# A hybrid attention decoder layer: head outputs turned one item earlier, second maps scaled one step earlier, the sum of the maps written over the second map

## What was changed

Three things are moved, and the table that gives out the projection work follows them.

- `turn_quad` of quad Q goes from item 4Q+13, step 0, to item 4Q+12, step 2, on PE; `quad_copy` goes from ahead of everything in item 4Q+13 to behind the projection copies of item 4Q+12, ahead of that item's exponents, on ACT. Behind the last item the old places stay.
- `scale_maps` goes from behind step 2 to behind step 1 of the big item, on DVE. `shares` counts its 1.9 us at step 1, and the 0.4 us of `turn_quad` at step 2 of item 4m.
- The sum of the maps is written to P[:, 1] in place of P[:, 0], and the transpose reads P[:, 1]. The exponent of map 0 then waits for the sum of item i-4 (`s_add`), and only that of map 1 waits for its transpose.

```diff
@@ shares
-                v = 2 * (0.23 + 0.00105 * w) + (1.9 if s == 2 and i % 2 == 0 else 0.0)
+                v = 2 * (0.23 + 0.00105 * w) + (1.9 if s == 1 and i % 2 == 0 else 0.0)
...
-            if s == 0 and i % 4 == 1 and 13 <= i < 138:
+            if (i % 4 == 0 and s == 2 and 12 <= i < ND) or (i % 4 == 1 and ND < i < 138):
                 p += 0.4
@@ sync
             e.dma_start_transpose(out=aT[big][(i // 2) % 2][:, 0:n, :],
-                                  in_=Pb[big][(i // 2) % 2][:, 0, 0:n * 128]).then_inc(s_tr[i % 4], 16)
+                                  in_=Pb[big][(i // 2) % 2][:, 1, 0:n * 128]).then_inc(s_tr[i % 4], 16)
@@ pool
-                e.tensor_tensor(out=P[:, 0, 0:w], in0=P[:, 0, 0:w], in1=P[:, 1, 0:w], op=ALU.add).then_inc(s_add, 1)
+                e.tensor_tensor(out=P[:, 1, 0:w], in0=P[:, 0, 0:w], in1=P[:, 1, 0:w], op=ALU.add).then_inc(s_add, 1)
@@ tensor
                     if s == 0 and i >= LAG:
-                        if i % 4 == 1 and i >= 13:
-                            turn_quad((i - 13) // 4)
                         pv(i - LAG)
+                    if s == 2 and i % 4 == 0 and i >= 12:
+                        turn_quad((i - 12) // 4)
@@ scalar
-            if i % 4 == 1 and i >= 13:
+            if i > ND and i % 4 == 1:
                 quad_copy((i - 13) // 4)
             for g in evacs_of(i):
                 evac(g)
+            if i < ND and i % 4 == 0 and i >= 12:
+                quad_copy((i - 12) // 4)
...
-                if i >= 4:
+                if i >= 4 and m == 0:
+                    e.wait_ge(s_add, i - 3)
+                elif i >= 4:
                     e.wait_ge(s_tr[i % 4], 16 * (i // 4))
@@ vector
-                if big == 0 and s == 2 and i >= 2:
+                if big == 0 and s == 1 and i >= 2:
                     scale_maps(i - 2)
```

## The program it belongs to

```python
h = rmsnorm(x, attn_norm_w)
qa, ka, va, qs, ksw, vs = split(h @ w_in)          # 4608 columns
# group A, 8 heads, two causal softmax maps of 64-d queries and keys each
s = q @ k.T * scale - slope[h] * dist              # for map 0 and map 1
a = softmax(s0) - lam * softmax(s1)
oa = rmsnorm(a @ va, subln_w) * (1 - lambda_init)  # 128-d values, per head
# group B, 16 query heads, 4 kv heads, sliding window of 128, learned sinks
ob = softmax([s_window, sink])[..., :-1] @ vs
x = x + concat(oa, ob) @ w_out
h = rmsnorm(x, ffn_norm_w)
x = x + (silu(h @ w_gate) * (h @ w_up)) @ w_down   # 5632 hidden
out = rmsnorm(x, final_norm_w)
```

## Baseline

| what | value |
|---|---|
| median of 3 runs | 3136.87 us |
| the runs | 3125.46, 3136.87, 3452.72 us |
| profiled execution, its time | 3137.72 us |
| its span on the slowest core (core 5) | 3136.4 us |
| spans of the 8 cores | 3104.7 to 3136.4 us |
| PE busy | 2903.2 us, 93% of the span |
| DVE, ACT, POOL busy | 997.8, 829.4, 564.1 us |
| group A, first to last exponent | about 148 to 824 us |

### Profiler output for the unedited kernel

One profiled execution on the slowest core, in us unless ns is written; L12 is line 12 of the kernel. 1 busy time (PEld: TensorE's weight loads), 2 busy tenths in 40 slices (PEclk: granted clock), 3 DMA queues, 4 the chain that ended last, 5 costly groups with the idle time before them and its releaser, 6 DMA issues.

```text
span 3136.4 us, 39827 instructions; the slowest of 8 cores (3104.7 to 3136.4 us)
## 1 busy us (share of the span) xinstructions
PE 2903.2 (93%) x15776; PEld 1389.5 (44%) x15776; DVE 997.8 (32%) x2917; ACT 829.4 (26%) x1907; POOL 564.1 (18%) x480
## 2 busy tenths in 40 slices
PE   4988888888896799799999999999999999999998
PEld 2554444433444344344444444444444444444443
DVE  3467776777478433200100100000111111110003
ACT  3556656656588311000000000000100000000000
POOL 2055554555400000000000000000100000000002
PEclk9999998999997899899999999999999999999999
DMA  9394655554566667585666556667956776666553
GB/s 204 81 96 71 85 78 76 76 80 75 79 106 145 135 190 195 118 103 74 81 81 81 70 74 131 115 127 115 166 96 102 115 113 94 129 96 133 80 80 114
DMA packets 544473, 334.14 MB, mean 107 GB/s; under 512 B 271136, under 2 KB 523168, under 8 KB 533664
## 3 DMA queue, kind: packets, MB, share of 16 engines
q0 software_dynamic: 299696, 165.69, 41.2%
q1 hardware_dynamic: 241968, 148.09, 19.1%
q10 hardware_dynamic: 2624, 17.83, 1.8%
HBM read 397.62 MB, written 50.33 MB: 143 GB/s over the span
## 4 chain that ended last, share of the span: by engine, by line
PE 78%; DMA 8%; issue 4%; POOL 3%; ACT 3%; DVE 2%; SPq 2%; another core or an unknown queue 0%; ACTq 0%; DVEq 0%; POOLq 0%
PE ps L926 39%; PE ps L942 19%; PE ps L748 7%; PE ps L894 6%; DMA aTbig<-Pbig 4%; PE ps L743 3%; POOL Pbig L655 2%; PE ps L788 2%; PE ps L839 1%; DMA wr<-w_in 1%; DMA aTsmall<-Psmall 1%; ACT PS L1093 1%; SPq L495 1%; DMA O_d<-osb 1%; ACT Pbig L1060 1%
## 5 line engine op out<-in xcount | busy, mean ns | idle before, releaser
L926 PE MATMUL ps<-hT,cr 128*128 128x512 bf16 x5632 | 1217.4, 379 | 21.4 <-DMA cr<-w_gate 21.4
L926 PEld LDWEIGHTS ps<-hT,cr 128*128 128x128 bf16 x5632 | 551.4, 98 | 687.1 <-DMA cr<-w_gate 21.9
L942 PE MATMUL ps<-cr,act 128*128 128x512 bf16 x2816 | 608.1, 379 | 0.0
L1332 DVE TENSOR_TENSOR act<-sg,ps 128x512 bf16<-128x512 f32 x176 | 121.0, 687 | 1092.8 <-PE ps L926 1092.8
L748 PE MATMUL ps<-hT,wr 128*128 128x512 bf16 x1664 | 415.6, 391 | 8.2 <-DMA wr<-w_in 7.1
L942 PEld LDWEIGHTS ps<-cr,act 128*128 128x128 bf16 x2816 | 275.5, 98 | 332.2
L1117 ACT ACTIVATE sg<-ps 128x512 f32<-128x512 f32 x176 | 105.1, 597 | 1115.2 <-PE ps L926 1115.2
L655 POOL TENSOR_TENSOR Pbig<-Pbig 128x2048 bf16<-128x2048 bf16 (+3 forms) x64 | 206.0, 3218 | 219.9 <-DVE Pbig L1206 219.9
L1060 ACT ACTIVATE Pbig<-Sbig,mn 128x1536 bf16<-128x1536 f32 (+7 forms) x128 | 207.2, 1620 | 107.8 <-DMA aTbig<-Pbig 69.9
L894 PE MATMUL ps<-wo,hT 128*128 128x512 bf16 x1024 | 225.9, 384 | 9.3 <-DVE xr L1318 9.3
L748 PEld LDWEIGHTS ps<-hT,wr 128*128 128x128 bf16 x1664 | 150.6, 100 | 184.7 <-issue 47.3
(11 more groups left out here) (108 smaller groups left out, 1803.3 us busy)
## 6 DMA issues: line engine op xcount, KB each, us to landing
cr<-w_gate POOLq DMA_DIRECT2D x44, 1024.0 KB, 9.6
cr<-w_up POOLq DMA_DIRECT2D x44, 1024.0 KB, 9.5
cr<-w_down POOLq DMA_DIRECT2D x40, 1024.0 KB, 9.6
xs<-x ACTq DMA_DIRECT2D x16, 1024.0 KB, 11.0
xr<-x SPq DMA_DIRECT2D x16, 1024.0 KB, 7.3
x_d<-xr SPq DMA_DIRECT2D x16, 1024.0 KB, 8.7
wr<-w_in POOLq DMA_DIRECT2D x26, 512.0 KB, 9.8
wo<-w_out POOLq DMA_DIRECT2D x4, 2048.0 KB, 27.4
```

The costliest lines, as they stand in the source:

```text
L926: i = e.matmul(out=ps[:, 4 * (F % 2) + j, :], lhsT=w[:, k, (f % 2) * 128:(f % 2 + 1) * 128], rhs=hT[:, hf, k, q * 512:(q + 1) * 512], star ...
L942: i = e.matmul(out=ps[:, t, :], lhsT=act[:, k, t * 128:(t + 1) * 128], rhs=w[:, k - 8 * p, :], start=(k == 0), stop=(k == NF - 1))
L1332: e.tensor_tensor(out=act[:, f, q * 512:(q + 1) * 512], in0=sg[:, q, :], in1=ps[:, 4 * (F % 2) + 2 + q, :], op=ALU.mult).then_inc(s_mul, 1)
```

## Expected

It took PE in group A to be bound by waits for ACT's copy and, in bad quads, the loop between landings. 3137.7 - 85.0 + 10 + 9 + 11 - 5 = 3077.7, so 3078 us; range 3056 to 3112.

## Timing with the edit

Change in run time: -2.4%.

| | before | after |
|---|---|---|
| median of 4 runs each, same chips | 3156.06 us | 3057.09 us |
| lowest run | 3125.46 us | 3046.53 us |
| ratio after / before | | 0.9758, 95% interval 0.9735 to 0.9780 |
| profiled execution, its span | 3137.7, 3136.4 us | 3050.6, 3049.3 us |

The kernel is 2.4% faster, and the interval lies clear of 2%. The ratio leaves disturbed runs out, the medians do not.

What follows compares the result with a forecast made beforehand.

Steps and rivals of the forecast that it cites:

- The copy's wait: PE's wait ahead of `pv` for ACT's copy of the turned quad, in group A: all gone, -85.0 us.
- The clock: PE's granted clock, 0.67 of full speed in one long wait: some comes back, up to -10 us, left uncertain.
- Rival (c): Everything is given back: DVE's waits hide beside PE and the clock recovers; 3050 us, chance 0.12.
- The wait in the scaling: DVE in `scale_maps` waits for small exponents, 1.3 us in T = 15 quads: +10 us there, +9 in T = 14 and 13.
- Map 0 waits for the sum: ACT's map 0 exponent waits for the sum, not the landing: 4.2 us to spare, costs nothing.
- The scaling one step earlier: On DVE, same work; POOL's sum and the transpose behind it start some 1.4 us sooner.
- Late landings: Transposes of items 4m at 10 asks: map 1 of item 4m+4 waits 1.2 us; about +11 us in all.
- The first head: Slow stretch from 141 to 226 us, waiting for landings: -5 us, between 0 and -12.
- The port: DVE's scale and POOL's sum share a port pair: 10 us more if the scale always came second by 1 us.
- (a): The waits change places: ACT's and DVE's chain keeps all quads at 20.1 us; 3105 us, chance 0.14.
- (b): Landings bound: transposes beside weight loads still hold about 12 quads for 2.7 us each; 3097 us, chance 0.10.
- (d): Slower: ACT and DVE become one ring, with ACT's copies waiting for PE's groups; 3208 us, chance 0.06.

Runs made afterwards that it cites:

- e1: The kernel before with only the turn and the copy moved, and the turn's 0.4 us in the table; ratio to the kernel before 0.9786.
- e7: The changed kernel with ACT's squares behind the exponents of item 4m+1 instead of ahead of them; ratio to the kernel before 0.9709.
- e5: The changed kernel with the scaling put back behind step 2; ratio to the kernel before 0.9712.
- e10: The changed kernel with the scaling one step earlier only in items below 16, behind step 2 in all others; ratio to the kernel before 0.9731.
- e3: The kernel before with only the sum written over the second map, map 0 waiting for the sum; ratio to the kernel before 0.9900.
- e2: The kernel before with only the scaling one step earlier, and its 1.9 us in the table; ratio to the kernel before 0.9936.
- e6: The changed kernel with the sum written over the first map again, both exponents waiting for the landing; ratio to the kernel before 0.9806.
- e9: The changed kernel run once more, with nothing altered; ratio to the kernel before 0.9753, median 3051.3 us.
- e11: The changed kernel with POOL's asks for weight pieces, from item 14 on, two items later; ratio to the kernel before 0.9729, median 3041.1 us.
- e8: The changed kernel with the old table of the projection work; ratio to the kernel before 0.9734.

## Looking back

### Why the prediction was right or wrong

The range held the time at its very edge (median 3057.1 against a low end of 3056), and that is luck: the profiled execution, with 3050.6, lies outside. The direction was right, and the case I gave most weight, a time within 2% of before, was wrong. The sum had -60 us; the profiled executions differ by 87, the ratio stands for 76. For the 28 quads the sum had PE's idle time fall by 53 us (82.8 of the copy, less 30 of new waits); it fell by some 55, and 31.8 us of waits are left, where "some 30" was forecast. So the idle time came out, and what is missing in the sum is PE's busy time.

- **The copy's wait, -85.0.** Right. It went to nothing, and e1 has it alone. What I did not see is how much the turn brings by itself: 2.1% of the 2.4.
- **The clock, left out of the sum as "up to -10".** This is the step that failed. With equal matmul records e1's PE time fell by 22 us. The row was there: a granted clock of 0.93 over 620 us of group A. As a mix of full and half speed (2.4 and 1.2 GHz) that is some 87 us at half speed, and 43 us to be had if PE had worked through all of it; it idled through part. The sum counted none of it. With -22 in it the sum would have been 3056, and the likeliest case faster by over 2%. Rival (c), with 0.12, had 3050 for another reason: its sum has no term for the clock and lets all new waits hide. They did not all hide, PE still waits 31.8 us, and the clock made up for that.
- **The wait in the scaling.** Its sizes were right: 1.3, 0.9 and 0.65 us forecast, 1.45, 0.92 and 0.70 measured. Its price came out right in size and wrong in place. "+1.2 us, eight times" rested on comparing DVE's chain from exponent to exponent (19.5) with PE's time from `pv` to `pv` (18.3), two cuts that hold different items. From exponent to exponent T = 15 quads take 19.7 us with the wait, with a quarter of it (e7), and without it (e5). In heads 5 and 6, where PE has less work to hide it, this quad takes 18.43 us, against 17.21 and 17.82 in e5: there the earlier scaling costs 1.2 and 0.6 us. In all, the two heads lose 7 us by e10. In the T = 14 and 13 quads of heads 1, 3, 4 and 7 PE's scores wait 1.0 and 0.7 us for DVE, where 0.55 was forecast; in all they wait 16.2 us in the 28 quads and 1.5 us in e5. In heads 1 to 4 the head times show no loss from it; e5 waits longer for landings there.
- **Map 0 waits for the sum, at no cost.** Right, and by e3 worth 1.0% alone.
- **The scaling one step earlier.** I took it for a gain through earlier landings. It is one when nothing else is moved (e2, 0.6%) and in the first head; with the turn moved it is worth nothing that these runs can tell (e1 beside e6) and costs a little with all three (e9 beside e10).
- **Late landings, +11.** Right in place and in size: behind the ten asks map 1 comes 1.0 to 1.8 us late where 1.2 was forecast, and PE's waits for landings in the 28 quads rose by 9 us. Of the 11.2 us that they are now, 3.6 are the one of item 108, which has no ask beside it and which I did not see coming. That the loads cause the late landings, which the prediction only argued, e11 shows; load and ask were moved together.
- **The first head, -5.** 7.5 us on the slowest core, 6 in the mean.
- **The table, nothing.** Right (e8).
- **The port.** The scale of item 23 at 261.38, 384 columns, took 0.96 us, while POOL's sum of item 21 ran from 260.32 to 262.21; before, it takes 0.32 us. Behind the first head's, which took 2.23 us, five scales of 384 columns took 0.94 to 0.96 us and five of 256 columns 0.77 to 0.78 in place of 0.29, each beside a sum; with those beside asks (below) it is 7 us of DVE's time, where the kernel before has one such scale. The 10 us that I allowed were not needed, but how much of the 7 reached the time no run shows. The Trainium skill, SBUF — State Buffer, "Who interferes with whom", says that a `tensor_scalar` of VectorE in its two-port mode and a GpSimd instruction block each other, whoever issues first. By that rule, the trace agrees for the sums.
- **The rivals.** (a) and (b) fell: of the 28 quads only two, with 20.8 and 25.3 us, take longer than 20.1, and bad quads went to 18, below the 20 that I gave as a sign of being right. (d), the ring of ACT and DVE, did not close; ACT's waits for PE's groups shrank with PE's holes.

### What to carry to other kernels

A copy that frees a bank for the engine at the bound belongs ahead of long work on its engine, wherever that engine still has a gap; here it cost no time and brought 2.1%. When waits of an engine at the bound are removed, count its clock too: take the granted clock of the stretch and compare it with a stretch without waits. Compare chains only when they are cut at the same instruction. And try a "sooner is better" move both by itself and by leaving it out of the whole change, since its worth depends on what else has been moved: by itself the earlier scaling brought 0.6%, and only its absence (e5, e10) showed that the whole is no worse without it.

### What the runs showed of the hardware

The DMA transpose of item 20 (128x1920) beside a load of 512 KB took 8.9 us to land in the kernel before and 8.1 in e9; in e11, without the load, 4.1 us. Asking for the load two items later, with no change to its size, was enough. Item 108's transpose, beside two copies of 256 KB, took 7.0 to 12.4 us over the eight cores of the changed kernel; in the kernel before, where the copies were issued 1 us ahead of it, 6.4 to 6.5 us. No run takes these copies away.

A scale on DVE can be slow beside POOL's ask for a load too, not only beside its sums. DVE and POOL in the changed kernel:

```profile
316.52 0.95 DVE L1212 TENSOR_SCALAR Psmall<-Psmall,kq 128x512 bf16<-128x512 bf16 x1
```

```profile
316.14 1.24 POOL L597 DMA_DIRECT2D wr<-w_in  x1
```

The scale of 512 columns, usually 0.35 us, ended at 317.47, just behind the ask's end at 317.38. All eight cores show it, with 0.93 to 0.95 us. It is not so beside every ask: the scale of 1536 columns at 164.60 took its usual 0.61 us beside the ask from 164.44 to 165.97. No run isolates the cause.
